# Who forms the corner sums of the second projection's weights: POOL, or VectorE between its additions

### Which function is being tuned?

```python
x = _layer_norm(DN_ALPHA * x + mix, p['ln_mix_g'][i], p['ln_mix_b'][i])
hid = jnp.square(jax.nn.relu(x @ p['ffn_w1'][i]))          # 1024 -> 4096
x = _layer_norm(DN_ALPHA * x + hid @ p['ffn_w2'][i], ...)   # 4096 -> 1024
```

### Which lines change?

The four sums of groups two to four move from POOL's stream to VectorE's, where they stand behind the M3 addition of the group before and ahead of its M7 addition. Group one's sums stay on POOL. The semaphores count as before.

```diff
@@ ffn_splits (POOL)
                 pool.wait_ge(w_split, n + 1)
-                pool.tensor_tensor(a22, a21, a22, ALU.add).then_inc(w_hi, 1)
-                pool.wait_ge(w_hi, q + 1)
-                pool.tensor_tensor(a21, a11, a21, ALU.subtract).then_inc(w_hi, 1)
-                pool.wait_ge(w_hi, q + 2)
-                pool.tensor_tensor(a11, a22, a11, ALU.subtract).then_inc(w_hi, 1)
-                pool.wait_ge(w_hi, q + 3)
-                pool.tensor_tensor(a12, a12, a11, ALU.subtract).then_inc(w_hi, 1)
+                if g == 0:
+                    (the same seven lines)
                 pool.wait_ge(w_hi, q + 4)
...
+        def corner_sums(dve, l, b, g):
+
+            n, q = panel_no(l, b, 4 + 2 * g), split_no(l, b, 4 + 4 * g)
+            raw = RAW[:, g % 2]
+            a11, a12, a21, a22 = (corner(raw, j, i) for i in range(2) for j in range(2))
+            dve.wait_ge(w_split, n + 1)
+            dve.tensor_tensor(a22, a21, a22, ALU.add).then_inc(w_hi, 1)
+            dve.tensor_tensor(a21, a11, a21, ALU.subtract).then_inc(w_hi, 1)
+            dve.wait_ge(w_hi, q + 1)
+            dve.tensor_tensor(a11, a22, a11, ALU.subtract).then_inc(w_hi, 1)
+            dve.wait_ge(w_hi, q + 3)
+            dve.tensor_tensor(a12, a12, a11, ALU.subtract).then_inc(w_hi, 1)
...
                 add(g, "M6", 0, 1, xbank(g))
                 add(g, "M3", 0, 1, ZB, "M6")
+                if g < 3:
+                    corner_sums(dve, l, b, g + 1)
                 add(g, "M7", 1, 1, xbank(g), "M5")
```

More of the change, by code:

```diff
@@ L674, in ffn_splits @@
                 pool.wait_ge(w_split, n + 1)
-                pool.tensor_tensor(a22, a21, a22, ALU.add).then_inc(w_hi, 1)
-                pool.wait_ge(w_hi, q + 1)
-                pool.tensor_tensor(a21, a11, a21, ALU.subtract).then_inc(w_hi, 1)
-                pool.wait_ge(w_hi, q + 2)
-                pool.tensor_tensor(a11, a22, a11, ALU.subtract).then_inc(w_hi, 1)
-                pool.wait_ge(w_hi, q + 3)
-                pool.tensor_tensor(a12, a12, a11, ALU.subtract).then_inc(w_hi, 1)
+                if g == 0:
+                    pool.tensor_tensor(a22, a21, a22, ALU.add).then_inc(w_hi, 1)
+                    pool.wait_ge(w_hi, q + 1)
+                    pool.tensor_tensor(a21, a11, a21, ALU.subtract).then_inc(w_hi, 1)
+                    pool.wait_ge(w_hi, q + 2)
+                    pool.tensor_tensor(a11, a22, a11, ALU.subtract).then_inc(w_hi, 1)
+                    pool.wait_ge(w_hi, q + 3)
+                    pool.tensor_tensor(a12, a12, a11, ALU.subtract).then_inc(w_hi, 1)
                 pool.wait_ge(w_hi, q + 4)
```

### What did one profiled run look like?

How to read it: one execution, slowest core, us unless ns; L and a number is a source line. 1 busy time by engine, 2 the same in 40 slices (tenths; PEclk the granted TensorE clock), 3 DMA queues, 4 the chain that set the end, 5 groups by cost and what they waited for, 6 DMA issues and landing times.

```text
span 3137.1 us, 51072 instructions
## 1 busy us (share of the span) xinstructions
PE 3012.0 (96%) x19688; PEld 2792.9 (89%) x19688; DVE 1704.2 (54%) x2598; ACT 904.6 (29%) x1587; POOL 1100.3 (35%) x775
## 2 busy tenths in 40 slices
PE   7998899999999999999989999999999999999997
PEld 7885789999999988999967878777998999999996
DVE  4877456444444454444358687878227444444445
ACT  4000543222222224111144444534106122222213
POOL 3232126545556432333201110112323655655540
PEclk9999999999999999999999999999999999999998
DMA  7555211111111113333255564747311111111111
GB/s 219 146 137 140 88 41 45 44 41 47 47 53 47 54 47 123 112 107 111 89 189 202 200 238 177 258 160 270 109 42 34 55 48 53 47 40 40 47 54 56
DMA packets 277973, 317.96 MB, mean 101 GB/s; under 512 B 25877, under 2 KB 217621, under 8 KB 276610
## 3 DMA queue, kind: packets, MB, share of 16 engines
q1 hardware_dynamic: 257577, 250.01, 25.8%
q10 hardware_dynamic: 12960, 40.04, 3.3%
q0 software_dynamic: 7296, 25.96, 2.4%
HBM read 224.63 MB, written 92.19 MB: 101 GB/s over the span
## 4 chain that ended last, share of the span: by engine, by line
PE 41%; PEld 20%; DVE 12%; issue 11%; POOL 7%; ACT 6%; DMA 1%; SPq 0%; POOLq 0%; PEldq 0%; another core or an unknown queue 0%; DVEq 0%; ACTq 0%
PE ps L416 10%; PE ps L417 9%; PE ps L418 9%; PEld ps L418 5%; PEld ps L416 4%; PEld ps L417 4%; PEld ps L794 2%; PEld ps L792 2%; PEld ps L793 2%; POOL WL L689 2%; POOL WL L673 2%; PE ps L2327 2%; PE ps L1379 2%; PE ps L1422 1%; ACT X L499 1%
## 5 line engine op out<-in xcount | busy, mean ns | idle before, releaser
L416 PE MATMUL ps<-AH,WH 128*128 128x352 f32 x3072 | 1000.2, 326 | 7.3 <-ACT SO L1100 4.1
L418 PE MATMUL ps<-AH,WL 128*128 128x352 f32 x3072 | 986.5, 321 | 0.0
L417 PE MATMUL ps<-AL,WH 128*128 128x352 f32 x3072 | 986.4, 321 | 0.0
L416 PEld LDWEIGHTS ps<-AH,WH 128*128 128x128 f32 x3072 | 577.5, 188 | 32.8 <-issue 22.6
L417 PEld LDWEIGHTS ps<-AL,WH 128*128 128x128 f32 x3072 | 578.7, 188 | 1.1 <-issue 0.2
L418 PEld LDWEIGHTS ps<-AH,WL 128*128 128x128 f32 x3072 | 577.8, 188 | 0.0
L401 POOL TENSOR_SCALAR WH<-RAW 128x1024 fp32r<-128x1024 f32 x144 | 171.9, 1194 | 836.0 <-PEq L423 636.2
L1003 DVE TENSOR_TENSOR X<-X,ps 128x352 f32<-128x352 f32 x504 | 262.6, 521 | 317.8 <-PE ps L794 163.6
L403 POOL TENSOR_TENSOR WL<-RAW,WH 128x1024 fp32r<-128x1024 f32 x144 | 377.4, 2621 | 12.0
L970 DVE TENSOR_TENSOR HR<-SGF 128x352 f32<-128x352 f32 x168 | 109.8, 658 | 290.6 <-ACT SGF L910 288.9
L910 ACT ACTIVATE SGF<-ps 128x352 f32<-128x352 f32 x192 | 88.4, 462 | 614.7 <-PE ps L418 608.9
(11 more groups left out here) (349 smaller groups left out, 5231.3 us busy)
## 6 DMA issues: line engine op xcount, KB each, us to landing
RAW<-in_ffn_w SPq DMA_DIRECT2D x128, 512.0 KB, 3.6
CT<-in_state_mlstm_C SPq DMA_DIRECT2D x32, 1024.0 KB, 5.4
out_C_s<-CT SPq DMA_DIRECT2D x32, 1024.0 KB, 5.7
RAW<-in_ml_w_in SPq DMA_DIRECT2D x32, 512.0 KB, 3.9
RAW<-in_conv_w_pw SPq DMA_DIRECT2D x24, 512.0 KB, 8.2
STK<-u_scratch SPq DMA_DIRECT2D x64, 184.0 KB, 3.8
xc_scratch<-XC ACTq DMA_DIRECT2D x16, 528.0 KB, 2.7
so_scratch<-SO ACTq DMA_DIRECT2D x16, 528.0 KB, 3.7
```

Of the source, the lines that this page charges most:

```text
L416: pe.matmul(ps[:, bank, 0:CW], wh[:, k, cols], hi[:, k, cs], start=(k == 0), stop=False)
L417: pe.matmul(ps[:, bank, 0:CW], wh[:, k, cols], lo[:, k, cs], start=False, stop=False)
L418: mm = pe.matmul(ps[:, bank, 0:CW], wl[:, k, cols], hi[:, k, cs], start=False, stop=(k == nk - 1))
```

### How long did it take before?

| what | value |
|---|---|
| time, median of three (lowest to highest) | 3140.47 us (3139.03 to 3143.45) |
| profiled execution: its own time, its span | 3138.85 us, 3137.1 us |
| granted TensorE clock, mean | 0.989 |
| busy, share of span: PE / PEld | 96% / 89% |
| busy, share of span: DVE / POOL / ACT | 54% / 35% / 29% |
| POOL's corner sums (four lines), 56 of each | 44.2 + 43.6 + 43.0 + 41.5 us busy |
| DVE's additions of line 1003, 504 of them | 262.6 us busy |
| one steady block (630.90 to 719.36 us): length, PE busy, DVE busy, POOL busy | 88.46, 88.11, 40.25, 47.50 us |

### What was predicted before the run?

TensorE was taken to bound the fourteen merged blocks; 0.48 us more waiting and 0.20 us for matmuls behind two more waits make 0.68 us a block, fourteen times 9.5 us: 3150.0 us, range 3141 to 3157 us.

### Did it help?

Run time stayed within half a per cent, up by 0.31%.

The changed kernel takes 3150.37 us (median of 8 runs, 3144.16 to 3154.37), against 3139.92 us for the kernel before on the same chips (8 runs, 3136.92 to 3143.45). The ratio is 1.0031, with a 95% interval of 1.0022 to 1.0040: slower by 0.3%, or 10.4 us. The profiled execution took 3149.55 us, its span is 3147.4 us and its mean granted clock 0.990.

What follows compares the result with a forecast made beforehand.

Steps and rivals of the forecast that it cites:

- The main cause: M5 of groups two to four: three waits of 0.33 us replace one of 0.51 us, 0.48 us more a block.
- The chain from M3's addition to M5: From the M3 addition to M5 of the next group: 5.77 us in all three groups, before 5.44 or 5.95 us.
- this one estimate: Four sums of 256 columns on VectorE: 1.58 us with a fixed part kept; 1.96 us unscaled, 1.43 us scaled by columns.
- The sum over a block: Merged block: 0.48 us of added waits and 0.20 us for matmuls behind two more waits, together 0.68 us.
- POOL's lighter load by itself gains nothing: Merged blocks: TensorE runs almost without a gap, so less work on POOL wins no time by itself.
- The rival: Four sums done in 1.25 us: chain 5.44 us, 0.51 us wait gone, 3133 us; faster by over 0.2% had chance 0.08.
- One step: Merged blocks: the delayed M7 addition holds up M4, but that time comes out of the M5 wait behind it.

### Why was the prediction right?

**The main cause: on VectorE the sums start too late for the groups that had not waited.** M5 of a group is the first product that needs the four sums, ScalarE's copy of them and POOL's split behind it. Counted from the start of the M3 addition of the group before, POOL's sums ended after 2.20 us for group two, 0.30 us for group three and 0.10 us for group four. On VectorE they stand behind that addition and end after 1.98 to 1.99 us in all three. M5 can then start after 5.77 us, and TensorE would be there after 5.44 us. Three waits of 0.40 to 0.43 us a block replace one of 0.60 us, a steady block goes from 88.46 to 89.12 us, and fourteen blocks make 9.2 us of the 10.4 us measured. With the sums placed one addition earlier, ahead of M3's, and the same work on the same engines, the block took 87.85 us and the kernel 3132.5 us.

**The chain from M3's addition to M5** was forecast at 5.77 us and measured at 5.78, 5.77 and 5.76 us. It was added up from rows: 0.44 us to the next operation, 1.58 us for the four sums, 1.23 us for ScalarE's copy and its handovers, 2.39 us for POOL's split, 0.13 us to TensorE. The sums, the one term that no row showed, measured 1.54 us. They had been scaled from operations of 352 columns with a fixed part kept: 0.42 us each for 256 columns against 0.52 us for 352. They came out 0.04 us shorter, and the steps behind them 0.05 us longer (1.25 us for ScalarE's copy and 2.42 us for POOL's split). Much hung on this one estimate, which was picked between 1.43 and 1.96 us: with these ends the same working gives about 3144 and 3166 us.

**The sum over a block** was forecast at 0.68 us and measured at 0.66 us. The forecast time was 3150.0 us, the measured one 3150.4 us; that they lie this close owes something to luck, as the kernel's runs spread over 10 us and the fourteen blocks explain 9.2 of the 10.4 us. A part of the rest is seen in the profiled execution: layer 1's first merged block ran at a mean granted clock of 0.93 there, 0.96 before, and took 48.85 us from its first seven-product matmul in place of 46.73 us. Behind waits of 2.36, 0.77 and 1.80 us its matmuls start 0.29 us apart, in place of 0.16 us, at the lower of the clock's two levels (1.2 GHz); before, they did so too, but for a shorter stretch. The change's waits explain about 0.7 us of the 2.1 us, as in layer 0's first block (47.38 against 46.67 us). The longer stretch is not tied to these waits: it had 20 steps of 0.29 us with the change and 9 before, but 19 with the spare operations on VectorE that read PSUM, where POOL keeps its sums, and 9 with only groups three and four moved. What sets it stays open.

**POOL's lighter load by itself gains nothing.** So the prediction said, and the runs agree, though none made POOL lighter and left the sums' timing alone: POOL's busy time in a block was 47.5 us before, 38.7 us with the change and 38.7 us with the sums one place earlier, and these blocks took 88.46, 89.12 and 87.85 us. With the same POOL load the block was 0.6 us shorter or 0.7 us longer than before; it follows when the last split ends.

**The rival, that sums of 1.25 us behind M3's addition would remove the old wait of group two from every block,** named the right prize, at 0.51 us a block and 3133 us. It is 0.61 us a block (88.46 to 87.85), and the earlier place took it: 8.0 us of the kernel. Against the changed kernel it came from the earlier start alone, since the sums take 1.54 us in both. Against the kernel before it took the shorter sums too: for group two they started 0.37 us later than on POOL, counted from M6's addition, but took 1.54 us in place of 3.18 us.

**One step was wrong, without harm.** The M7 addition, which the sums delay, was said to hold up the product M4, and M4's loss to come out of the next M5's wait. In the changed kernel it ended at 687.60 us, 0.15 us before M4 started, and M4's step is a normal 0.16 us. With the added work alone (VectorE operations of the same length whose results nobody uses, one operand in PSUM, the sums left on POOL) the kernel took 3141.4 us against 3140.8 us. It holds only while nothing stretches VectorE's work: with both operands of these operations in SBUF, the kernel took 3215.3 us, as single operations met POOL's split and took up to 2.57 us in place of 0.42 us.

**The parts add up.** With group two alone moved, the block took 88.27 us and the kernel 3137.9 us; with groups three and four alone moved, 89.35 us and 3153.2 us. Group two gains 0.19 us a block from the move, since its wait was longer on POOL; groups three and four lose 0.89 us together, since they had not waited at all. The sum of the two, 0.70 us, is close to the 0.66 us with all three moved.

### What carries over to other kernels?

An operation moved to a less busy, faster engine starts when its place in that engine's stream comes up, so before moving it, add up the chain from the operation ahead of it to the consumer and compare it with the consumer's own pace; here one place in the stream decided between 0.3% slower and 0.3% faster. A test that adds load to an engine has to keep the load's neighbours too: the same four operations cost nothing or 75 us, depending on whether another engine's work could block them.

### What did the runs show of the hardware?

The added VectorE operations with two SBUF inputs were held up by a POOL operation that ran beside them: 0.42 us became up to 2.57 us beside a split of about 2.4 us, and the operation that a split or a sum of POOL caught ended 0.28 us after it. With one of the inputs in PSUM, all 168 stayed at 0.41 to 0.42 us in the same places. The Trainium skill, "SBUF — State Buffer", section "Who interferes with whom", says that a VectorE instruction with two SBUF inputs contends with a GpSimd instruction that reads SBUF, and that one with at most one SBUF input, outside the modes that use two ports, doesn't; these runs agree, with the numbers above. That the change itself never pays for this comes from its order of work: POOL stands still while the sums run, in all 168 of them.
